# Modulation rows of a hybrid diffusion block moved from VectorE and GpSimd to 32-column strips on TensorE, with the convolution taps spread over fewer heads

## The chip, the cores and the metric

The kernel runs on the 8 NeuronCores of one Trainium2 chip, as one program with other data on each core. No core sends anything to another. The metric is the device time in microseconds of the slowest core. The median before is 718.73 us over 3 runs (717.96 to 720.81).

## The reference

One layer (`DEPTH` is 1) over 1024 latent tokens and 256 context tokens of width 1024. Two parts of it matter here.

```python
mx = silu(c) @ w_mod + b_mod                 # 1 x 6144: shift, scale, gate, twice
sh1, sc1, g1, sh2, sc2, g2 = split(mx, 6)
mc = silu(c_ctx) @ w_mod + b_mod             # of this only csh1, csc1 are used
hx = modulate(rmsnorm(x, g_norm1), sh1, sc1)
px = hx @ w_in                               # q, k, v, convolutions, gates
...
u = dwconv(a * sigmoid(g), conv_d) + conv_d_b        # 31 taps, 512 channels
y_cf = silu(layernorm(u, ln_g, ln_b)) @ w_d_out
...
x = x + g1 * (merged @ w_o)
x = x + g2 * swiglu(modulate(rmsnorm(x, g_norm2), sh2, sc2), ...)
```

`sh1` and `sc1` are wanted at the start. The other four products of `silu(c)` with `w_mod` (`sh2`, `sc2`, `g1`, `g2`, 4096 columns, 16 MB of weights) are wanted late: these are the **late rows**. The 31-tap convolution is the **taps**.

## The kernel before

Every core computes its own 128 latent tokens, and for them the keys and values of 896 tokens and the long convolution's input for all 1024. All weights stream from HBM as 107 chunks of 128 x 2048 floats (1 MB), in the fixed order of the table `CHUNKS`, by DMAs that SyncE (SP) issues **strictly in that order** (`chunk_load`, L474 to L495). A planner, `ring_plan`, gives each chunk a place in SBUF. In the first half there are only three places, and a chunk's DMA is issued when the last reader of the chunk before it in its place has signalled (`freed`). The chunks named ("late", 0) to ("late", 15) hold the late rows, two chunks for each of eight groups of 512 columns.

The stages, each in program order on every engine:

- **start**: `mod_rows` multiplies 8 chunks ("mod") by `silu(c)` on TensorE. The two vectors are a stationary operand of 128 x 2, and the chunk is the moving one.
- **u** (L717 to L738): eight steps `s` on TensorE of 48 matmuls each. GpSimd splits each half chunk into a high and a low part (`split`, L518), and VectorE convolves each result (`conv3`). Between steps TensorE makes filter blocks (`lag_block`, L688 to L695).
- **kv** (L741 to L770): keys, then values. Then the keys are turned (L628), the queries computed (`group`, L776), and `late_columns` brings late rows into columns.
- **own** (`own_chunk`, L823): the core's own columns of the projection, beside the Fourier part of the long convolution.
- **heads**: eight attention heads `h`. For each, TensorE does gate half 1 (L776), values of head h-1 (L888), scores (L868), gate half 2 and the turn of the weights (L628). VectorE takes the scores' maximum (L1581, `a_s`), does six rounds of taps in two times three (`cf_taps`, L1542, four instructions a round) around its copy `a_pt`, which `values` waits for.
- **branches, output projection, FFN**: split products of three matmuls each (L710 to L712), their high parts from ScalarE (L1041), their low parts from VectorE (L1624) and GpSimd (L620).

Late rows 0 to 7 and 14, 15 are summed on VectorE (`late`, L1356; four multiply-adds of 128 x 512 a chunk), 8 to 13 on GpSimd (`late`, L575; a multiply and an add for each of four). The result `macc` is a sum per partition, and TensorE sums over partitions with a matrix of ones (`late_columns`, `late_row`, L898).

Of the kernel before, what the change touches and what calls it, by code (L numbers as in the profile page):

```python
# [24 lines left out]
ALU = mybir.AluOpType  # L25
# [69 lines left out]
for _name, _n in (("g1", KT), ("g2", KT), ("qg", 1), ("kg", 1), ("ca", 3 * NB), ("chy", 9 * NB),  # L95
                  ("cd", CFK * NB), ("cdb", NB), ("lng", NB), ("lnb", NB), ("bmod", 6 * KT), ("c", 2 * KT),
                  ("fb", 3), ("freq", 1), ("eps", 1), ("edge", 8), ("turn", 9), ("back", 9), ("last", 8),
                  ("here", 4), ("halo", 2), ("lag", 9), ("dir", 9)):
# [63 lines left out]
def layer_program(nc, w, xc, xown, vec, mats, deltas, skip, filt, w4, bias, gbias, out):  # L162
    with ExitStack() as ctx:
# [8 lines left out]
        cs = sb("cs", [P, 2 * KT])  # L172
# [8 lines left out]
        kr = sb("kr", [P, 3, KEYT * HEADS])  # L181
# [25 lines left out]
        mrow = at("mrow", 58, [2, 4, HALF])  # L207
# [19 lines left out]
        macc = at("macc", 193, [P, DB])  # L227
# [9 lines left out]
        ksq = at("ksq", 158, [P, DB])  # L237

# [17 lines left out]
        macc2 = [at(f"macc2_{i}", kb, [P, DB]) for i, kb in enumerate((197, 158))]  # L256

        a_b = [at(f"a_b{i}", kb, [P, KEYS]) for i, kb in enumerate((14, 56))]
        late_t = at("late_t", 17.5, [P, DB])
# [7 lines left out]
        gb_row = at("gb_row", 169, [1, 4, DB])  # L267
# [46 lines left out]
        s_late = sem("s_late")  # L314
        s_lacc = sem("s_lacc")
        s_lsum = sem("s_lsum")
        s_lrow = sem("s_lrow")
        s_gate0 = sem("s_gate0")
        s_csg = sem("s_csg")
        s_cs = sem("s_cs")  # L320
# [103 lines left out]
        def read_by_pe(k):  # L424
            return k not in SPLIT_KINDS and k != "late"

        def freed(n):
# [4 lines left out]
            if kind == "late":  # L432
                return s_late, rank(n, lambda k: k == "late")
# [80 lines left out]
        def _(pool):  # L514
# [58 lines left out]
            steps = Steps(pool, s_pool)  # L573

            def late(m):  # L575

                g, kh = divmod(m - 8, 2)
                acc = macc2[g % 2]
                place = arrived(pool, "late", m)
                if kh == 0 and g >= 2:  # L580
                    pool.wait_ge(s_lsum, 4 + g - 1)
                for k in range(4):
                    wk, ck = place[:, k * DB:(k + 1) * DB], cs[:, 2 * (4 * kh + k):2 * (4 * kh + k) + 1]
                    if kh == 0 and k == 0:
                        ins = nc.gpsimd.tensor_scalar(acc[:, :], wk, ck, 0.0, ALU.mult, ALU.add)
                    else:
                        steps.done(nc.gpsimd.tensor_scalar(late_t[:, :], wk, ck, 0.0, ALU.mult, ALU.add))
                        ins = nc.gpsimd.tensor_tensor(acc[:, :], acc[:, :], late_t[:, :], ALU.add)
                    if k < 3:
                        steps.done(ins)  # L590
                if kh:

                    steps.done(ins)
                    if g == 0:
                        pool.wait_ge(s_gb, 16)
# [1286 lines left out]
```

## Time and profile before

| | before |
|---|---|
| median of 3 runs | 718.73 us (717.96 to 720.81) |
| span of the profiled execution, slowest core (core 3) | 691.3 us |
| spans of the eight cores | 682.6 to 691.3 us |
| TensorE busy | 576.7 us (83%) |
| VectorE busy | 491.8 us (71%) |
| GpSimd busy | 306.4 us (44%) |
| ScalarE busy | 223.2 us (32%) |
| HBM read | 122.69 MB |

The span runs from the first to the last instruction of a core. For the profiled execution no other time is given than this span; the median of the timed runs is 27.4 us above it, which is what lies around the instructions of a launch. The busy shares are averages over stages of which each has its own limit, so the stages have to be read one by one.

### The profile page before, as it was taken

The numbers are of one execution on the slowest core, as the hardware profiler recorded it, in microseconds if no ns is written. First come the engines' busy times: TensorE is split into PE (matmuls) and PEld (weight loads), VectorE is DVE, ScalarE is ACT, GpSimd is POOL, SyncE is SP. The second block draws the span as 40 slices with busy tenths as digits, with TensorE's granted clock in tenths as the row PEclk, the third lists the DMA queues.
The fourth block names the chain that finished last, engine by engine and source line by source line (L and its number), as shares of the span: only waits on it lengthen the run. The fifth ranks groups of instructions, "written<-read, shape, count | busy, mean of one in ns | idle before, by whom it ended". The sixth has DMA issues, their size and how long they took to land. (4 is left out here: it accounts for less than half of the span.)

```text
span 691.3 us, 6348 instructions; the slowest of 8 cores (682.6 to 691.3 us)
## 1 busy us (share of the span) xinstructions
PE 576.7 (83%) x2380; PEld 402.1 (58%) x2380; DVE 491.8 (71%) x587; ACT 223.2 (32%) x251; POOL 306.4 (44%) x173
## 2 busy tenths in 40 slices
PE   2797389599999999999966687579988786999997
PEld 0122268377677888778755343246547664777775
DVE  3659799977445069242999999996575978577773
ACT  1620232112111030233221032214336445676671
POOL 0009596222223234002777879950652830554442
PEclk9999599899999999999998897759997887999999
DMA  8987011003303310589720399707784969899910
GB/s 231 325 293 244 1 61 62 0 1 121 122 1 122 121 62 12 175 292 315 253 80 13 128 310 339 218 19 239 267 297 164 337 209 346 282 314 336 341 72 31
DMA packets 19875, 123.63 MB, mean 179 GB/s; under 512 B 2114, under 2 KB 3266, under 8 KB 6147
## 3 DMA queue, kind: packets, MB, share of 16 engines
q1 hardware_dynamic: 17968, 118.98, 51.3%
q10 hardware_dynamic: 1876, 4.24, 2.2%
q8 instruction: 19, 0.31, 0.2%
q14 instruction: 12, 0.10, 0.0%
HBM read 122.69 MB, written 0.52 MB: 178 GB/s over the span
## 5 line engine op out<-in xcount | busy, mean ns | idle before, releaser
L620 POOL TENSOR_TENSOR raw_lo<-raw,raw_hi 128x2048 fp32r<-128x2048 f32 x14 | 69.5, 4963 | 86.8 <-ACT raw_hi L1041 72.4
L1624 DVE TENSOR_TENSOR raw_lo<-raw,raw_hi 128x2048 fp32r<-128x2048 f32 x27 | 76.0, 2816 | 27.3 <-ACT raw_hi L1041 27.2
L1041 ACT ACTIVATE raw_hi<-raw 128x2048 fp32r<-128x2048 f32 x41 | 78.4, 1913 | 35.3 <-PE ps L712 35.3
L776 PE MATMUL ps<-raw,ho 128*128 128x512 f32 x144 | 73.1, 655 | 6.4 <-DVE own_t L1500 6.0
L710 PE MATMUL ps<-h_hi,whi 128*128 128x512 f32 x128 | 55.0, 430 | 26.5 <-DVE h_lo L1321 17.9
L1542 DVE SCALAR_TENSOR_TENSOR cfo<-cfm,v_sb,cfo 128x128 f32<-128x128 f32 x120 | 70.3, 659 | 0.2
L823 PE MATMUL ps<-ho,raw 128*128 128x130 f32 (+1 forms) x384 | 50.5, 291 | 11.3 <-DVE own_t L1500 8.2
L823 PEld LDWEIGHTS ps<-ho,raw 128*128 128x128 f32 x384 | 49.2, 198 | 17.1 <-issue 17.1
L523 POOL TENSOR_TENSOR zero<-zero 128x1 f32<-128x1 f32 x16 | 7.2, 447 | 114.1 <-PE ps L712 114.1
L776 PEld LDWEIGHTS ps<-raw,ho 128*128 128x128 f32 x144 | 28.9, 210 | 43.8 <-issue 36.3
L712 PE MATMUL ps<-h_hi,wlo 128*128 128x512 f32 x128 | 51.4, 402 | 0.0
L711 PE MATMUL ps<-h_lo,whi 128*128 128x512 f32 x128 | 51.3, 401 | 0.0
L710 PEld LDWEIGHTS ps<-h_hi,whi 128*128 128x128 f32 x128 | 25.1, 196 | 35.5 <-issue 27.0
L710 PE MATMUL ps<-whi,h_hi 128*128 128x512 f32 x112 | 44.2, 395 | 0.4 <-DVE o L1402 0.4
L712 PE MATMUL ps<-whi,h_lo 128*128 128x512 f32 x112 | 43.6, 389 | 0.0
L711 PE MATMUL ps<-wlo,h_hi 128*128 128x512 f32 x112 | 43.6, 389 | 0.0
L652 PE MATMUL ps<-raw,cs 128*2 128x512 f32 x64 | 32.0, 653 | 12.0 <-DMA raw<-in_w 12.0
L526 POOL TENSOR_TENSOR wlo<-raw,whi 128x1024 fp32r<-128x1024 f32 x16 | 41.1, 2571 | 1.3
L1041 ACT ACT_TABLE_LOAD x27 | 34.6, 1283 | 16.1 <-POOL accb L561 14.0
L710 PE MATMUL ps<-raw_hi,h_hi 128*128 128x512 f32 x88 | 36.8, 418 | 1.9 <-DVE h_lo L1687 1.9
L712 PE MATMUL ps<-raw_hi,h_lo 128*128 128x512 f32 x88 | 35.4, 402 | 0.0
L532 POOL TENSOR_TENSOR xr<-xr,rstd 128x1024 f32<-128x1024 f32 x4 | 13.2, 3314 | 50.2 <-DVE rstd L1261 50.2
(255 smaller groups left out, 1241.1 us busy)
## 6 DMA issues: line engine op xcount, KB each, us to landing
raw<-in_w SPq DMA_DIRECT2D x107, 1024.0 KB, 8.3
xr<-in_xc SPq DMA_DIRECT2D x8, 640.0 KB, 18.3
a_b<-in_bias ACTq DMA_DIRECT2D x8, 320.0 KB, 6.1
ho<-in_xc SPq DMA_DIRECT2D x1, 632.0 KB, 11.4
xo_t<-in_xown ACTq DMA_DIRECT2D x1, 512.0 KB, 11.3
out<-x1n SPq DMA_DIRECT2D x2, 256.0 KB, 2.0
m_sb<-in_mats ACTq DMA_DIRECT2D x1, 384.0 KB, 7.0
f_sb<-in_filt SPq DMA_DIRECT2D x1, 352.0 KB, 6.4
```

Source lines behind the costliest of these rows:

```text
L526: nc.gpsimd.tensor_tensor(wlo[:, s % 2, :], part, whi[:, s % 2, :].bitcast(F32), ALU.subtract).then_inc(s_split, 1)
L532: nc.gpsimd.tensor_tensor(xr[:, k, 0:T], xr[:, k, 0:T], rstd[:, 0:T], ALU.mult).then_inc(s_xp, 1)
L620: nc.gpsimd.tensor_tensor(raw_lo[SLOT[WHERE[kind, i]]][:, :], place[:, :], hi_place(kind, i)[:, :].bitcast(F32), ALU.subtract).then_inc(s_ ...
L652: mm = mmul(bank(ROW_BANK[g])[0:2, :], cs[:, 2 * kk:2 * kk + 2], place[:, k * HALF:(k + 1) * HALF], start=kk == 0, stop=kk == KT - 1)
L710: mmul(o, a_hi, b_hi, start=start, stop=False)
L711: mmul(o, a_hi, b_lo, start=False, stop=False)
L712: return mmul(o, a_lo, b_hi, start=False, stop=stop)
L776: mm = mmul(o, x[:, k0 + k, :], place[:, k * width:(k + 1) * width], start=start and k == 0, stop=stop and k == n - 1)
L823: mm = mmul(o, place[:, (KT * j + k) * P:(KT * j + k + 1) * P], ho[:, k, t0:t0 + width], start=k == 0, stop=k == KT - 1)
L1041: return nc.scalar.activation(o, i, f, **kw)
L1542: own.mark(stt(out=o, in0=x, scalar=wj, in1=o, op0=ALU.mult, op1=ALU.add))
L1624: tt(raw_lo[SLOT[WHERE[kind, i]]][:, :], place[:, :], hi_place(kind, i)[:, :].bitcast(F32), ALU.subtract).then_inc(s_lod, 1)
```

## The change

TensorE takes over all late rows. The vector is now kept in `csp`, 128 x 8 x 32, of which two columns of 32 hold numbers and the others zero. For each chunk `strips` issues four matmuls, one for each block of 128 rows, into four strips of 32 PSUM partitions of one bank: strip k takes `tile_position` (0, 32k). ScalarE copies the bank (`late_out`), and a second matmul, with a column `sel` that picks one row of each strip or with the ones, adds the four strips. `mod_rows` at the start uses the strips too. VectorE only adds the bias to what comes out (`late_take`, `gate_row`); for that the bias of the gate rows is loaded as 128 x 4 x 512 (1 MB), not as one row of 8 KB. The taps go eight rounds a head (twice four), and so end in head 3, not in head 5. The inverse transform (`inverse`), the layer norm's sums and the last gate row move to earlier places. The table of chunks and the places in SBUF are as before.

```diff
+            def strips(o, place, kh):
+                for k in range(4):
+                    s = slice(32 * k, 32 * k + 32)
+                    mm = mmul(o[s, :], csp[:, 4 * kh + k, :], place[:, k * HALF:(k + 1) * HALF], start=kh == 0,
+                              stop=kh == 1, tile_position=(0, 32 * k))
+                return mm
 def mod_rows(j):
-                for k in range(4):
-                    kk = 4 * kh + k
-                    mm = mmul(bank(ROW_BANK[g])[0:2, :], cs[:, 2 * kk:2 * kk + 2], place[:, k * HALF:(k + 1) * HALF],
-                              start=kk == 0, stop=kk == KT - 1)
-                mm.then_inc(s_used, 1)
+                strips(bank(ROW_BANK[g]), place, kh).then_inc(s_used, 1)
+            def late_rows(m):
+                g, kh = divmod(m, 2)
+                place = arrived(pe, "late", m)
+                if kh == 0 and g:
+                    pe.wait_ge(s_ltaken, g)
+                strips(bank(5 if g < 4 else 7), place, kh).then_inc(s_used, 1)
 def late_columns(g):
-                pe.wait_ge(s_lacc, g + 1)
+                pe.wait_ge(s_lcp, g + 1)
-                    mm = mmul(ps[:, o:o + 2], macc[:, i * P:(i + 1) * P], ones[:, 0:2], start=True, stop=True)
+                    mm = mmul(ps[:, o:o + 2], lrow[:, i * P:(i + 1) * P], vcol("sel", 0, 2), start=True, stop=True)
 # u stage, TensorE, end of step s
                 if s >= 2:
                     lag_block(s - 2 if s < 5 else 2 * s - 6)
-                if s == 6:
+                if s in (3, 4, 6, 7):
+                    late_rows((3, 4, 6, 7).index(s))
+                if s == 5:
                     late_columns(0)
 # behind kv, TensorE
-            late_columns(2)
+            late_rows(4)
+            late_rows(5)
             pe.wait_ge(s_kn, 1)
             for c in range(NB):
+                if c == 1:
+                    late_columns(2)
+                if c == 2:
+                    late_rows(6)
+                    late_rows(7)
 # heads, TensorE, end of head h
                 turn_weights(h)
-                if h == 2:
-                    late_row(0)
-                if h == 3:
+                if h == 0:
                     inverse()
+                if h == 1:
+                    late_rows(8)
+                if h:
+                    late_rows(8 + h)
 # heads, VectorE
-                cf_taps(3)
+                cf_taps(4)
...
-                cf_taps(3)
-                if h >= 6:
-                    late(8 + h, macc2[1])
+                cf_taps(4)
 # heads, GpSimd
             hi_lo(z_hi[Z_A][:, :, :], z_lo[Z_A][:, :, :], z[Z_A][:, :, :], s_zlop)
-            for m in range(8, 12):
-                late(m)
             for i in range(2):
                 place = arrived(pool, "branch", i)
...
-            late(12)
             pool.wait_ge(s_zhy, 1)
...
-            late(13)
 # who frees a late chunk
-            if kind == "late":
-                return s_late, rank(n, lambda k: k == "late")
             return s_used, rank(n, read_by_pe)
```

TensorE's order at the end of the u stage and the start of kv, before. `tap_t` is the filter block of `lag_block`, `whi` and `wlo` the split weights, and a name in brackets is a semaphore that the instruction waits for.

```order
L694 MATMUL ps<-tap_t,m_sb 128x512 [waits s_kdev,s_tap]
L695 MATMUL ps<-tap_t,m_sb 128x512
L710 MATMUL ps<-whi,h_hi 128x512 [waits s_cv,s_clo,s_split]
L711 MATMUL ps<-wlo,h_hi 128x512
L712 MATMUL ps<-whi,h_lo 128x512
```

The same place in the changed kernel:

```order
L663 MATMUL ps<-tap_t,m_sb 128x512 [waits s_kdev,s_tap]
L664 MATMUL ps<-tap_t,m_sb 128x512
L607 MATMUL ps<-raw_63,csp 32x512 [waits s_raw2]
L607 MATMUL ps<-raw_63,csp 32x512 x3
L691 MATMUL ps<-whi,h_hi 128x512 [waits s_cv,s_clo,s_split]
```

The four strips of ("late", 3) now stand ahead of the first key matmul, with a wait for the DMA of that chunk (`s_raw2`).

TensorE's order behind kv, before; `kraw` are the keys that are turned, and `raw_61`, `raw_62` in L776 the query chunks:

```order
L706 MATMUL ps<-m_sb,macc 128x2 [waits s_lacc]
L706 MATMUL ps<-m_sb,macc 128x2 x3
L628 MATMUL ps<-m_sb,kraw_106 128x128 [waits s_vev,s_kn]
...
L776 MATMUL ps<-raw_61,ho 128x512 [waits s_raw0]
L776 MATMUL ps<-raw_61,ho 128x512 x3
L776 MATMUL ps<-raw_62,ho 128x512 [waits s_raw1]
```

The same place in the changed kernel, with the turns between left out:

```order
L607 MATMUL ps<-raw_63,csp 32x512 [waits s_ltaken,s_raw2]
L607 MATMUL ps<-raw_63,csp 32x512 x3
L607 MATMUL ps<-raw_61,csp 32x512 [waits s_raw0]
L607 MATMUL ps<-raw_61,csp 32x512 x3
L593 MATMUL ps<-m_sb,kraw_106 128x128 [waits s_vev,s_kn]
...
L687 MATMUL ps<-v_sb,lrow 128x2 [waits s_lcp]
...
L607 MATMUL ps<-raw_62,csp 32x512 [waits s_ltaken,s_raw1]
L607 MATMUL ps<-raw_62,csp 32x512 x3
L607 MATMUL ps<-raw_63,csp 32x512 [waits s_raw2]
L607 MATMUL ps<-raw_63,csp 32x512 x3
...
L759 MATMUL ps<-raw_61,ho 128x512 [waits s_raw0]
```

Four late chunks stand between the last value matmul and the queries, where there was none, and the query chunks lie in the places that these four free.

## Rows read from the trace of the kernel before

**Rows 1.** The page: its first line.
```profile
span 691.3 us, 6348 instructions; the slowest of 8 cores (682.6 to 691.3 us)
```

**Rows 2.** Stretches: length; busy of PE, PEld, DVE, ACT, POOL; PE clock; DMA share, GB/s.
```profile
200.00:240.00 40.00, 39.60 (x167) 30.32 (x166) 9.68 (x17) 3.69 (x4) 10.78 (x9) 1.00 0.25 93
...
400.00:440.00 40.00, 32.35 (x100) 16.66 (x99) 39.69 (x70) 14.47 (x18) 34.21 (x33) 0.87 0.94 303
```

**Rows 3.** Timeline, TensorE, 160 to 290 us: its only row with a wait.
```profile
212.75 0.50 PE L710 MATMUL ps<-whi,h_hi 128*128 128x512 f32 x1 [0.40 <-DVE o L1402]
```

**Rows 4.** Timeline, TensorE, the start: start, length, instruction, count.
```profile
41.05 2.68 PE L675 MATMUL ps<-sqs,m_sb 128*128 128x512 f32 x6
...
51.64 7.03 PE L652 MATMUL ps<-raw,cs 128*2 128x512 f32 x16
```

**Rows 5.** Timeline of all engines and SP's queue, end of the u stage.
```profile
206.45 1.02 PE L688 MATMUL ps<-w_sb,f_h 128*128 128x512 f32 x2
...
208.62 0.79 PE L710 MATMUL ps<-whi,h_hi 128*128 128x512 f32 x1
...
210.46 0.80 SPq L495 DMA_DIRECT2D raw<-in_w  x2
...
215.26 2.33 DVE L1369 SCALAR_TENSOR_TENSOR macc<-raw,cs,macc 128x512 f32<-128x512 f32 x3 [1.24 <-DMA raw<-in_w]
```

**Rows 6.** Timeline, TensorE and ScalarE, behind kv.
```profile
288.64 0.95 PE L706 MATMUL ps<-m_sb,macc 128*128 128x2 f32 x8
288.84 3.54 ACT L1041 ACTIVATE v_tok<-ps 128x512 f32<-128x512 f32 x7 [29.25 <-PE ps L712]
...
302.40 4.55 PE L823 MATMUL ps<-ho,raw 128*128 128x158 f32 x32
```

**Rows 7.** Timeline, VectorE, heads 0, 3 and 7: the scores' maximum.
```profile
399.24 1.09 DVE L1581 CUSTOM_DVE_ANT_0 a_s<-ps,a_b 128x896 f32<-128x896 f32 x1
...
460.95 1.09 DVE L1581 CUSTOM_DVE_ANT_0 a_s<-ps,a_b 128x896 f32<-128x896 f32 x1
...
517.64 1.08 DVE L1581 CUSTOM_DVE_ANT_0 a_s<-ps,a_b 128x896 f32<-128x896 f32 x1
```

**Rows 8.** Timeline, VectorE, heads 2 and 3: twelve taps each.
```profile
433.46 19.68 DVE L1542 SCALAR_TENSOR_TENSOR cfo<-cfm,v_sb,cfo 128x128 f32<-128x128 f32 x12
...
468.05 3.24 DVE L1542 SCALAR_TENSOR_TENSOR cfo<-cfm,v_sb,cfo 128x128 f32<-128x128 f32 x12
```

**Rows 9.** Timeline, GpSimd, heads: first late chunk; splits of ("branch", 0) and ("branch", 1).
```profile
402.89 1.31 POOL L585 TENSOR_SCALAR macc<-raw,cs 128x512 f32<-128x512 f32 x1 [3.23 <-DMA raw<-in_w]
...
439.06 1.90 POOL L569 TENSOR_SCALAR raw_hi<-raw 128x2048 fp32r<-128x2048 f32 x1
...
447.52 4.49 POOL L571 TENSOR_TENSOR raw_lo<-raw,raw_hi 128x2048 fp32r<-128x2048 f32 x1
```

**Rows 10.** Timeline, TensorE, heads 3 to 5, and the turn behind branch A.
```profile
453.83 3.22 PE L888 MATMUL ps<-v_tok,a_pt 128*128 128x64 f32 x14 [12.98 <-issue]
456.98 3.35 PE L868 MATMUL ps<-kT,qT 64*128 64x512 f32 x4
460.26 6.26 PE L776 MATMUL ps<-raw,ho 128*128 128x512 f32 x8
...
473.95 1.77 PE L868 MATMUL ps<-kT,qT 64*128 64x512 f32 x4
475.65 3.70 PE L776 MATMUL ps<-raw,ho 128*128 128x512 f32 x8
...
484.99 1.77 PE L868 MATMUL ps<-kT,qT 64*128 64x512 f32 x4
486.69 1.12 PE L898 MATMUL ps<-macc,m_sb 128*128 128x512 f32 x2
...
533.38 0.60 PE L628 MATMUL ps<-m_sb,a_o 128*128 128x128 f32 x4
```

**Rows 11.** The chain that ended last, in the FFN.
```profile
600.69 0.86 PE ps L898 x2
```

More of the change, by code:

```diff
@@ L424, in read_by_pe @@
         def read_by_pe(k):
-            return k not in SPLIT_KINDS and k != "late"
+            return k not in SPLIT_KINDS
         def freed(n):
@@ L571, in hi_lo @@
                 nc.gpsimd.tensor_tensor(lo, whole, hi.bitcast(F32), ALU.subtract).then_inc(done, 1)
[L573 to L581, printed above, removed]
-                for k in range(4):
[L583 to L595, printed above, removed]
-                    ins = nc.gpsimd.tensor_tensor(acc[0:1, :], acc[0:1, :], gb_row[:, g, :], ALU.add)
-                ins.then_inc(s_late, 1)
-                pool.wait_ge(s_late, m + 1)
             pool.wait_ge(s_ownev, 3 * NB)
             hi_lo(z_hi[Z_A][:, :, :], z_lo[Z_A][:, :, :], z[Z_A][:, :, :], s_zlop)
-            for m in range(8, 12):
-                late(m)
             for i in range(2):
@@ L907, in inverse, with ln_sum @@
                 mm.then_inc(s_inv, 1)
-            def ln_sum(x, o, ready, done):
+            def ln_sum(x, ready, done):
                 pe.wait_ge(ready, 1)
-                pe.wait_ge(s_lrow, 2)
                 for c in range(NB):
-                    mm = mmul(bank(7)[:, o:o + P], ones, x[:, c, :], start=c == 0, stop=c == NB - 1)
+                    mm = mmul(bank(5)[:, 0:P], ones, x[:, c, :], start=c == 0, stop=c == NB - 1)
                 mm.then_inc(done, 1)
@@ L958, in _ @@
             branch(Z_A)
+            late_row(7)
             pe.wait_ge(s_ao, HEADS)
@@ L1060, in row_out, with late_out @@
                 act.wait_ge(s_used, 2 * g + 2)
-                copy(mrow[:, g, :], bank(ROW_BANK[g])[0:2, :]).then_inc(s_mrowc, 1)
+                copy(mrow[:, g, :], bank(ROW_BANK[g])).then_inc(s_mrowc, 1)
+            def late_out(g):
+                act.wait_ge(s_used, rank(WHERE["late", 2 * g + 1], read_by_pe))
+                if 0 < g < 4:
+                    act.wait_ge(s_lsum, g)
+                if g >= 6:
+                    act.wait_ge(s_lsum, g - 1)
+                if g < 4:
+                    copy(lrow[:, :], bank(5)).then_inc(s_lcp, 1)
+                else:
+                    copy(lrow2[g % 2][:, :], bank(7)).then_inc(s_lcp, 1)
             for k in range(KT):
@@ L1314, in _ @@
             ins.then_inc(s_mod1, 1)
+            nc.vector.memset(csp[:, :, 1:2], 0.0).then_inc(s_csl, 1)
             dve.wait_ge(s_mod1, 1)
@@ L1354, in tap, with late_take @@
                 ins.then_inc(s_tap, 1)
[L1356 to L1379 removed]
+            def late_take(g):
+                c = slice(4 * (g % 2), 4 * (g % 2) + 4)
+                dve.wait_ge(s_lsum, g + 1)
+                tt((aff2 if g >= 2 else sh2)[:, c], ps[:, 5 * HALF:5 * HALF + 8:2], vcol("bmod", 3 * KT + 4 * g, 4),
+                   ALU.add).then_inc(s_ltaken, 1)
             def by_block(x):
@@ L1449, in _ @@
             ins.then_inc(s_kn, 1)
-            for m in range(4, 8):
-                late(m, macc)
-            dve.wait_ge(s_lsum, 4)
-            own.mark(tt(sh2[:, :], ps[:, 5 * HALF:5 * HALF + 2 * KT:2], vcol("bmod", 3 * KT, KT), ALU.add))
-            tt(aff2[:, :], ps[:, 5 * HALF + 2 * KT:5 * HALF + 4 * KT:2], vcol("bmod", 4 * KT, KT),
-               ALU.add).then_inc(s_mod1, 1)
-            own.wait()
-            dve.wait_ge(s_mod1, 4)
+            late_take(2)
+            late_take(3)
+            dve.wait_ge(s_ltaken, 4)
             own.done(stt(out=aff2[:, :], in0=aff2[:, :], scalar=1.0, in1=vcol("g2", 0, KT), op0=ALU.add,
```

151 lines of the change are left out of this document (69 added, 82 removed).

## The prediction, made before the changed kernel had run

> **What bounds the kernel now.** I read the page first for the span (691.3 us on core 3, [rows 1]); the change is added up against this one execution, and the median of the runs is 27.4 us above it. Then the busy time by stretch, because no engine is the bound throughout: from 200 to 240 us TensorE is busy 39.6 of 40 us at full clock and VectorE 9.7; from 400 to 440 us VectorE is busy 39.7 and TensorE 32.4, with DMA at 0.94 [rows 2]. Then TensorE's timeline: from 160 to 288 us it has one wait, of 0.40 us [rows 3]. So in the u and kv stages every microsecond given to TensorE is a microsecond of the kernel, and what VectorE gets rid of there is worth nothing. In the heads it is the reverse: twelve taps take 19.68 us in head 2 and 3.24 us in head 3 [rows 8]. The slow twelve lie beside GpSimd, which works without a break from 402.9 us and splits two chunks from 439.06 to 452.0 [rows 9]. VectorE hardly moves while GpSimd is in such an instruction, and TensorE stands 12.98 us behind it and starts again at half clock [rows 10].
>
> **The price of one late chunk on TensorE: S.** No strips are in this trace. The nearest rows are `mod_rows`: 16 instructions for two chunks take 7.03 us [rows 4], so a chunk costs 3.5 us in 8 instructions (each matmul is two) of 0.44 us. If strips gain nothing, S is 3.5. It can't be below two instructions' 0.88 us, say 1.0 with the issue. Between them: the two instructions of one strip use the same cells and stand one behind the other, so only the second of a strip and the first of the next can run together. That is five steps of 0.44, S = 2.2. I take 2.2, as it follows from the order in which the instructions stand.
>
> The Trainium skill (TensorE: Matmul & The Clock Gate, Part 3 on packing small matmuls) has three column tiles run 2.38 times as fast as one by one, and says that matmuls start and end in program order. Carried to four tiles its ratio is 3.2, an estimate from that page, and would make S 1.1; the start in order is what gives five steps when each matmul is two instructions. The row has neither, and no run here shows it yet.
>
> **The change part by part.**
>
> *Start, +1.* `mod_rows` gets shorter, but the sums behind it (2.68 us, [rows 4]) wait for VectorE's squares and not for it, so nothing is gained. TensorE does less just before them and may be at half clock: between 0 and +2.7. One small memset ahead of the scales is 0.1. I take 1.
>
> *Late rows 0 to 3, +4S = 8.8.* They stand at the ends of steps 3, 4, 6 and 7, where nothing covers them. Their copies (ScalarE) and bias adds (VectorE) lie beside a full TensorE step, so they cost nothing. If ScalarE were late, its filter copies would be, and TensorE's next block with them.
>
> *A new wait for ("late", 3), +8.0.* This chunk goes to the place of the first key chunk. SP may issue it only when GpSimd has split that chunk's second half, and GpSimd begins this when step 7's matmuls end, at 206.7. SP issues at 210.46, and VectorE's wait for it ends at 215.26; TensorE is through with step 7 at 208.62 [rows 5]. VectorE had little behind this wait. Now the whole kv stage stands behind it: 215.26 - 208.62 = 6.6 us, and each row before it moves both ends alike. TensorE then starts cold. After the long wait of head 2 a gate half took 6.26 us for 3.70 [rows 10], 2.6 us lost; for this wait I take 1.8. The 0.40 of [rows 3] is covered: 6.6 + 1.8 - 0.4 = 8.0, between 0 (should the chunk come early) and 9.
>
> *Behind kv, +6.7.* Before, 13.8 us lie between the end of the values (288.64) and the first own chunk (302.40) [rows 6]. Now, counted from 288.64: rows 4 and 5 end at 4.4, the first turns (0.8) at 5.2. `late_columns(2)` waits for ScalarE, which copies `v_tok` for 3.54 us and then the bank (0.6), by 5.0; columns end at 6.0, the second turns at 6.8. Rows 6 and 7 end at 11.2, the third turns at 12.0, two query groups of 3.45 at 18.9, turns and columns at 20.5. The query chunks follow rows 4 and 6 into their places: issue to landing is 4.8 us [rows 5] and a further chunk 3.5 (1.05 MB at 303 GB/s, [rows 2]), so they land at 10.5 and 14.0, in time. 20.5 - 13.8 = 6.7. With S = 1.0 the chunks set the pace and it is 4.1; with 3.5, 11.9.
>
> *Own stage, 0.* It shifts as a whole.
>
> *Heads, -8.7.* GpSimd loses its late rows, so taps run at 3.24/12 = 0.27 us, and half a head's 16 take 4.3 us. A head on TensorE is 484.99 - 473.95 = 11.0 us from scores to scores [rows 10], and two halves of taps with VectorE's other work fit into it: TensorE sets the pace, with S on top. From 399.24 [rows 7]: head 0 takes 12.0 (the inverse moved here is about 1); head 1 11.0 + 2S = 15.4, so 426.6. Head 2 is the exception. GpSimd now goes straight to ("branch", 0), which SP issues only behind ("late", 11), whose place row 8 frees at the end of head 1. With late 8 landed at 402.9 [rows 9] and 3.5 us a chunk, eight more chunks and the 1 MB of biases new on ScalarE's queue, that is about 432. Its two splits and the small one of `z` block VectorE for 14.8 us. Some taps of head 2 are done by then, the rest are not, TensorE waits again and starts cold: the maximum of head 3 comes at 451, against 460.95 [rows 7]. Head 3 is 14.5 + S (cold), 467.9; head 4 has late row, layer sum and strips, 12.8 + S, 482.9; head 5 11.0 + S, 496.1; head 6 11.9 + S, 510.2, against 517.64 [rows 7]. From there 8.1 to branch A, and A warm 5.5: 523.8, with the last late row 524.7, against 533.38 [rows 10]. That is -8.7. The layer norm's correction, which now lies in head 5 with GpSimd idle, is in it. With S = 1.0 it is about -16.3, with 3.5 +3.7.
>
> *Branches to the end, -0.9.* The chunks of the branches land behind the gates as before, a few us ahead of need. Only the late row in the FFN is off the chain (0.86, [rows 11]).
>
> **Sum:** 1 + 8.8 + 8.0 + 6.7 - 8.7 - 0.9 = +14.9 us. On the profiled span that is 706.2, on the median 718.7 + 14.9 = **733.6 us**. With S = 3.5: 1 + 14 + 8 + 11.9 + 3.7 - 0.9 = +37.7, 756.4 us. With S = 1.0: 1 + 4 + 8 + 4.1 - 16.3 - 0.9 = -0.1, 718.6 us.
>
> By the Trainium skill's ratio (S 1.1) the sum would be about 720; by [rows 4] as they stand, 756.
>
> **The rivals.**
>
> 1. *Strips gain nothing*, 756 us. For it: no row shows two matmuls at a time, and four strips want four times the moving data at once. Against it: they use different cells and different PSUM partitions. The Trainium skill (TensorEngine Tiling (Array Packing), Key Properties) adds that a change of tiling mode drains the engine; each late chunk would have two. No row prices that, and it speaks for the upper side.
> 2. *Strips overlap fully*, 718.6 us, no change that can be told. For it: different cells. Against it: each matmul is two instructions on the same cells. The ratio of the Trainium skill named above (TensorE: Matmul & The Clock Gate, Part 3) stands nearest to this one.
> 3. *The heads gain more: faster.* Place: head 2. If GpSimd's splits did not stop the taps (or fell where VectorE is idle), head 3's maximum would come 10.6 us sooner and TensorE would stay warm, 2.6 more. That is -13.2: 720.4 with S = 2.2, about 705 with S = 1.0. A gain over 0.5% needs S below about 1.8, since a microsecond of S is worth 12.5 of the sum. Against it: the same splits cost the same in the rows before [rows 8, 9], and the table of chunks is not changed.
>
> **How the numbers follow.** Forecast (S near 2.2) 0.38, rival 1 0.22, rival 2 0.20, rival 3 0.17, something else 0.03. The range goes from 707 (most of rival 3) to 758 (rival 1): about 0.19 lies outside. The forecast's own range is 724 to 742. 0.5% (3.6 us) is about what a measurement of this kernel can tell from no change. Faster: 0.12 of rival 3 and 0.08 of rival 2, 0.20. Same: 0.07 of rival 2 and 0.05 of rival 3, 0.12. Slower: the rest, 0.68.
>
> **What the changed profile would show.** The pace of the strips: eight instructions of a chunk in 2.2 us, with starts in pairs. A wait of TensorE of about 6.6 us for the DMA ahead of the first key matmul, and half clock behind it. The own stage begins about 24.5 us later than at 302.40. The maxima of the heads in steps of 12, 15, 25, 17, 15, 13, 14. No GpSimd instruction between `z_lo` and the split of ("branch", 0), and taps at 0.27 us but for those beside the two splits. The prediction is wrong if S is far from 2.2, if ("late", 3) lands before step 7 ends, or if the heads take under 100 or over 120 us from the first maximum to the last (118.4 before, 111 by the steps above).

## The result, and the profile after

The changed kernel takes **729.12 us** (median of 13 runs, 722.80 to 743.99) against 718.62 us for the kernel before beside it (13 runs): ratio **1.0126, 95% interval 1.009 to 1.0163**, about 9 us slower (the ratio leaves disturbed runs out). Forecast were 733.6 us and +14.9. The side was right. Two inputs of the sum, the price S of a strip chunk and the length of the heads before, were wrong by more than 10 us each, in opposite directions.

First the page of the changed kernel: its first line, the engines, and the group of its strips (busy, mean ns of one; idle before, and what ended it).

```profile
span 727.0 us, 6513 instructions; the slowest of 8 cores (713.9 to 727.0 us)
...
PE 610.7 (84%) x2508; PEld 430.5 (59%) x2508; DVE 425.8 (59%) x546; ACT 227.5 (31%) x259; POOL 254.6 (35%) x125
...
L607 PE MATMUL ps<-raw,csp 128*32 128x512 f32 x192 | 32.6, 770 | 25.6 <-DMA raw<-in_w 23.2 <-ACT rstd L1026 2.4
```

This execution took 728.8 us, so 1.8 us lie around the span, not the 27.4 I had read off before. With these 1.8 us the profiled execution of [rows 1] took 693.1 us, about 26 us less than the median of its kernel. What makes executions differ is the granted clock. Below are three cores of one later trace of the kernel before (`before_third`): span and mean granted clock, then two windows of core 0 and two of core 6 (columns as in [rows 2]).

```profile
core 0: 714.9 us, clock 0.847
...
core 2: 692.3 us, clock 0.894
...
core 6: 682.0 us, clock 0.926
```
```profile
140.00:300.00 160.00, 160.00 (x567) 122.45 (x566) 73.71 (x112) 19.67 (x25) 41.09 (x33) 0.81 0.19 73
...
620.00:700.00 80.00, 80.00 (x315) 65.82 (x314) 54.16 (x33) 48.46 (x39) 37.88 (x9) 0.81 0.71 238
```
```profile
140.00:300.00 160.00, 158.09 (x656) 119.16 (x655) 83.02 (x121) 25.63 (x35) 41.01 (x33) 1.00 0.26 92
...
620.00:680.00 60.00, 54.85 (x241) 42.99 (x239) 39.09 (x28) 34.16 (x29) 27.09 (x6) 1.00 0.52 177
```

There are two dense stretches of TensorE, the u and kv stages and the FFN. In each of them a core has 1.00 or 0.81 throughout: core 6 has 1.00 in both, core 2 has 0.81 in the FFN (10 us more), core 0 has it in both (33 us more). A run lasts as long as its slowest core, so its time is largely a draw. I therefore compare cores whose mean granted clock is above 0.915, which have 1.00 in both stretches (in `one_strip`, where three cores just above 0.915 had 0.81 in the FFN, above 0.93). That gives far more numbers with far less scatter. The runs were made on several chips, so each row has the kernel before that ran beside it:

| kernel | median us (runs) | before beside it | cores above 0.915: mean span (n) |
|---|---|---|---|
| before, all its runs | 707 to 719 by chip | | 684.3 (211) |
| changed | 729.1 (13), 727.9 (8) | 718.6, 717.6 | 696.1 (34) |
| late3_behind_kv0 | 714.0 (6) | 715.8 | 688.6 (28) |
| six_taps | 723.4 (6) | 715.8 | 696.8 (20) |
| one_strip | 754.5 (6) | 715.8 | 727.7 (12) |
| splits_after_taps | 705.6 (13) | 707.1 | 681.8 (76) |
| splits_on_act_dve | 706.8 (14) | 707.1 | 681.6 (80) |
| both_mended | 699.9 (6) | 707.1 | 674.3 (32) |
| before_splits_moved | 699.7 (6) | 707.1 | 672.4 (34) |
| early_on_vector | **690.2** (7) | 717.6 | **662.1** (36) |
| all_splits_off_pool | 693.4 (6) | 717.6 | 666.2 (26) |

At equal clock the change costs 11.8 us. Where it lies is read from two cores with the same number and 1.00 in both stretches: core 6 of `before_third` and core 6 of the second run of the changed kernel (`changed_again`, span 691.6).

| step (time from the span's start) | before | changed | difference | forecast | forecast with S = 1.0 |
|---|---|---|---|---|---|
| first key matmul | 207.82 | 220.88 | +13.1 | +17.8 | +13.0 |
| first own chunk | 302.02 | 320.01 | +4.9 | +6.7 | +4.1 |
| first maximum | 398.83 | 416.85 | 0.0 | 0 | 0 |
| branch A | 515.29 | 528.04 | **-5.3** | -8.7 | **-16.3** |
| end | 682.0 | 691.6 | -3.1 | -0.9 | -0.9 |
| sum | | | +9.6 | +14.9 | -0.1 |

(Core 7 of the same two traces gives +13.6; its wait for the late chunk is 8.40 us and not 6.04. The forecast for the heads ran on to the turn behind branch A: 7.4 of its 8.7 us lie before the last maximum, the rest belongs to the row "end".)

**The start and the two windows of [rows 2].** Core 4 of the changed kernel: the sums that answer to [rows 4], and the mod chunk behind them, in TensorE's timeline; then the windows.

```profile
39.35 5.13 PE L644 MATMUL ps<-sqs,m_sb 128*128 128x512 f32 x6 [3.58 <-DVE sqs L1305]
44.41 1.07 PE L607 MATMUL ps<-raw,csp 128*32 128x512 f32 x8
```
```profile
200.00:240.00 40.00, 31.98 (x105) 19.65 (x104) 12.09 (x22) 4.29 (x5) 7.12 (x6) 0.76 0.17 53
400.00:440.00 40.00, 29.49 (x143) 22.52 (x143) 38.81 (x39) 4.54 (x8) 33.17 (x15) 0.84 0.17 61
```

The sums are at half clock now (5.13 us for 2.68): TensorE stood idle for 3.58 us just ahead of them, where it had `mod_rows` before. From 200 to 240 us TensorE, full before, lacks 8 us: the new wait, below.

**The strips.** The same core, TensorE's timeline (start, length): two late chunks, then one.

```profile
459.08 1.92 PE L607 MATMUL ps<-raw,csp 128*32 128x512 f32 x16
...
473.02 1.06 PE L607 MATMUL ps<-raw,csp 128*32 128x512 f32 x8
```

Eight instructions take 1.06 us, so S is about 1.0 and not 2.2. Four strips run side by side although each matmul is two instructions.

**The new wait.** The same core, from the last filter block to the first key matmul:

```profile
225.93 1.23 PE L664 MATMUL ps<-tap_t,m_sb 128*128 128x512 f32 x2
235.17 1.93 PE L607 MATMUL ps<-raw,csp 128*32 128x512 f32 x8 [8.02 <-DMA raw<-in_w]
237.03 0.80 PE L691 MATMUL ps<-whi,h_hi 128*128 128x512 f32 x1
237.63 0.63 PE L692 MATMUL ps<-wlo,h_hi 128*128 128x512 f32 x1
```

As forecast, TensorE stands before ("late", 3) and starts again at half clock: 1.93 us for the eight instructions, which take 1.26 on this core in the u stage (there at 0.81), and 0.63 for a key matmul that takes 0.43 at 238.90. In [rows 3] there was 0.40 of waiting.

**Behind kv.** TensorE of `changed_again`, core 6, between the last value and the first own chunk; it answers to [rows 6].

```profile
301.17 1.92 PE L607 MATMUL ps<-raw,csp 128*32 128x512 f32 x16
303.02 0.98 PE L593 MATMUL ps<-m_sb,kraw 128*128 128x128 f32 x7
305.35 1.05 PE L687 MATMUL ps<-v_sb,lrow 128*128 128x2 f32 x8 [1.35 <-ACT lrow L1026]
306.26 0.96 PE L593 MATMUL ps<-m_sb,kraw 128*128 128x128 f32 x7
307.16 1.92 PE L607 MATMUL ps<-raw,csp 128*32 128x512 f32 x16
...
314.90 3.70 PE L759 MATMUL ps<-raw,ho 128*128 128x512 f32 x8 [1.47 <-DMA raw<-in_w]
```

Each part of the forecast chain is there, the wait for ScalarE's copy (1.35) and for the query chunk (1.47) too.

**The heads.** VectorE, then GpSimd, then VectorE's instructions in two of those stretches (busy, count), all on core 4 of the changed kernel.

```profile
481.06 1.09 DVE L1570 CUSTOM_DVE_ANT_0 a_s<-ps,a_b 128x896 f32<-128x896 f32 x1 [1.82 <-issue]
...
482.45 16.69 DVE L1529 SCALAR_TENSOR_TENSOR cfo<-cfm,v_sb,cfo 128x128 f32<-128x128 f32 x16
...
499.84 3.24 DVE L1529 SCALAR_TENSOR_TENSOR cfo<-cfm,v_sb,cfo 128x128 f32<-128x128 f32 x12
...
508.72 1.09 DVE L1570 CUSTOM_DVE_ANT_0 a_s<-ps,a_b 128x896 f32<-128x896 f32 x1 [5.45 <-PE ps L857]
```
```profile
481.40 1.90 POOL L565 TENSOR_SCALAR raw_hi<-raw 128x2048 fp32r<-128x2048 f32 x1 [38.14 <-DMA raw<-in_w]
483.39 4.53 POOL L567 TENSOR_TENSOR raw_lo<-raw,raw_hi 128x2048 fp32r<-128x2048 f32 x1
487.89 1.94 POOL L565 TENSOR_SCALAR raw_hi<-raw 128x2048 fp32r<-128x2048 f32 x1
489.91 4.50 POOL L567 TENSOR_TENSOR raw_lo<-raw,raw_hi 128x2048 fp32r<-128x2048 f32 x1
```
```profile
483.40:487.90 4.50, 4.50 (x2) 1.00 1.00 353
...
496.40:499.20 2.80, 2.77 (x12) 0.50 0.99 407
```

GpSimd has nothing from `z_lo` to the splits (38.14 us of waiting), as forecast, and the taps are quick, but the collision of [rows 8, 9] is still there, one head later (on 15 of the 16 cores of the two traces; on core 2 of `changed_again` it is in head 2, 24.6 us): in 4.50 us of a GpSimd subtraction VectorE has two taps in hand, and behind the splits 12 in 2.80. The step of this head is 27.7 us between neighbours of 13.1.

### The profile page after: what moved, and what is told of

Same layout as the page of the kernel before. It is cut to its first block, busy times and chain, and to the rows that moved or that the text cites. A ratio compares the mean times of both kernels' runs of the same rounds, so it can differ in the third digit from the quotient of the medians.

```text
span 727.0 us, 6513 instructions; the slowest of 8 cores (713.9 to 727.0 us)
## 1 busy us (share of the span) xinstructions
PE 610.7 (84%) x2508; PEld 430.5 (59%) x2508; DVE 425.8 (59%) x546; ACT 227.5 (31%) x259; POOL 254.6 (35%) x125
## 4 chain that ended last, share of the span: by engine, by line
PE 58%; DVE 21%; DMA 2%; issue 2%; ACT 2%; POOL 0%; DVEq 0%; ACTq 0%; POOLq 0%
PE ps L691 12%; PE ps L692 12%; PE ps L693 12%; PE ps L759 6%; DVE cfo L1529 3%; DVE acca L1514 2%; PE ps L812 2%; PE ps L593 2%; DMA raw<-in_w 2%; PE ps L607 2%; DVE mrg L1631 2%; PE ps L857 2%; PE ps L881 1%; DVE pa L1511 1%; DVE own_t L1486 1%
## 5 line engine op out<-in xcount | busy, mean ns | idle before, releaser
L759 PE MATMUL ps<-raw,ho 128*128 128x512 f32 x144 | 68.6, 621 | 6.7 <-DVE own_t L1487 4.3
L692 PE MATMUL ps<-h_lo,whi 128*128 128x512 f32 x128 | 54.4, 425 | 0.0
L607 PE MATMUL ps<-raw,csp 128*32 128x512 f32 x192 | 32.6, 770 | 25.6 <-DMA raw<-in_w 23.2
L691 PE MATMUL ps<-whi,h_hi 128*128 128x512 f32 x112 | 48.0, 429 | 0.0
L692 PE MATMUL ps<-wlo,h_hi 128*128 128x512 f32 x112 | 47.1, 421 | 0.0
L693 PE MATMUL ps<-whi,h_lo 128*128 128x512 f32 x112 | 47.1, 421 | 0.0
L1529 DVE SCALAR_TENSOR_TENSOR cfo<-cfm,v_sb,cfo 128x128 f32<-128x128 f32 x120 | 44.6, 449 | 0.1
L691 PE MATMUL ps<-raw_hi,h_hi 128*128 128x512 f32 x88 | 40.0, 455 | 1.9 <-DVE h_lo L1676 1.9
L1026 ACT ACT_TABLE_LOAD x27 | 34.6, 1283 | 14.4 <-POOL accb L557 12.3
L692 PE MATMUL ps<-raw_lo,h_hi 128*128 128x512 f32 x88 | 38.9, 442 | 0.0
L693 PE MATMUL ps<-raw_hi,h_lo 128*128 128x512 f32 x88 | 38.8, 441 | 0.0
## 6 DMA issues: line engine op xcount, KB each, us to landing
xo_t<-in_xown ACTq DMA_DIRECT2D x1, 512.0 KB, 10.5
```

Source lines behind the costliest of these rows:

```text
L607: mm = mmul(o[s, :], csp[:, 4 * kh + k, :], place[:, k * HALF:(k + 1) * HALF], start=kh == 0, stop=kh == 1, tile_position=(0, 32 * k))
L691: mmul(o, a_hi, b_hi, start=start, stop=False)
L692: mmul(o, a_hi, b_lo, start=False, stop=False)
L693: return mmul(o, a_lo, b_hi, start=False, stop=stop)
L759: mm = mmul(o, x[:, k0 + k, :], place[:, k * width:(k + 1) * width], start=start and k == 0, stop=stop and k == n - 1)
L1026: return nc.scalar.activation(o, i, f, **kw)
```

## Experiments

**1. Scatter, and what lies around the span.** The kernel before, unchanged.

> The kernel before, unchanged, for a second trace of it and for the scatter between two copies of one kernel: ratio 1.00 within 0.3%. Reading A: its first profiled execution (span 691.3 us, granted clock 0.923 to 0.935) was an unusual one, and most executions have spans near 717 us and a granted clock near 0.88, as most executions of the changed kernel have; then about 2 us lie around the span and not 27. Reading B: 27 us lie around the span of every execution; then this trace again shows a span near 691 and granted clock 1.00 from 160 to 320 us. The changed kernel's own trace (span 727.0, time 728.8) speaks for A.

Ratio 0.998 (0.9905 to 1.0056). Reading A holds: in 12 runs 1.8 us lie between the slowest core's span and the time. But its trace had 1.00 from 160 to 320 us as well (spans up to 694.8), so a typical execution has not "spans near 717" on all cores: one core in three or four is there, and one is enough.

**2. The price of a chunk when nothing overlaps.** The copies and sums behind the strips, not shown, then take 32 rows too.

```diff
-                    s = slice(32 * k, 32 * k + 32)
-                    mm = mmul(o[s, :], csp[:, 4 * kh + k, :], place[:, k * HALF:(k + 1) * HALF], start=kh == 0,
-                              stop=kh == 1, tile_position=(0, 32 * k))
+                    mm = mmul(o[0:32, :], csp[:, 4 * kh + k, :], place[:, k * HALF:(k + 1) * HALF],
+                              start=kh == 0 and k == 0, stop=kh == 1 and k == 3, tile_position=(0, 0))
```

> The changed kernel, but all four matmuls of a late or mod chunk go one after the other through the first strip of 32 columns into the same 32 rows of PSUM (the sums behind them then take those 32 rows), so that none can run beside another. It prices S and tests the sum. In the changed kernel eight instructions of a chunk take 1.06 us at full clock, 1.26 at 0.81 and 1.93 at half. My theory: without the overlap they take 3.5 us at full clock, four times as long per pair of instructions (0.87 us), and 7 at half clock; the whole becomes 20 to 35 us slower than the changed kernel (my sum says 15 for late rows 0 to 7, counting what the query chunks cover, up to 20 in the heads where TensorE sets the pace, and nothing at the start). Rival 1 (overlap is not what makes the strips short, the narrow stationary tile is): still 1.1 to 1.5 us a chunk and the same time. Rival 2 (the heads have slack, VectorE or DMA sets their pace): S is 3.5, but only 10 to 15 us slower.

31.6 us more than the changed kernel (727.7 for 696.1), inside the 20 to 35 of my theory. On its core 2 a chunk in the u stage takes

```profile
163.41 3.62 PE L606 MATMUL ps<-raw,csp 128*32 128x512 f32 x8
```

against 1.06: four strips together are 3.4 times as fast as one by one. The prediction worked out, as an estimate from the Trainium skill (TensorE: Matmul & The Clock Gate, Part 3 on packing small matmuls), 3.2 and S = 1.1; the measurement agrees with that and not with my five steps. The sum's dependence on S holds less well. Its two ends (S = 1.0 and 3.5) lie 37.8 us apart, 15.1 us for one us of S, which for 3.62 - 1.06 gives 38.7; measured are 31.6, or 12.3 for one. The 12.5 that rival 3 names is the slope below S = 2.2 only. Above the kernel before, this version is 43.4 us slower (727.7 for 684.3), where rival 1 had 37.7.

**3. The wait ahead of the keys.** Late chunk 3 is multiplied behind the first kv step.

```diff
-                if s in (3, 4, 6, 7):
-                    late_rows((3, 4, 6, 7).index(s))
+                if s in (3, 4, 6):
+                    late_rows((3, 4, 6).index(s))
...
+                    if part == 0 and sub == 0:
+                        late_rows(3)
```

> The changed kernel, but the late chunk 3 is multiplied behind the first of the eight kv steps (part 0, sub 0), not at the end of step 7, so that the first key matmul no longer stands behind its DMA. In the changed kernel's trace TensorE waits 8.02 us for this chunk and starts again at half clock (its 8 instructions take 1.93 us for 1.26). My theory (the wait is a real loss): the wait of 8.0 us goes, with it about 1 us of slow start; 7 to 9 us less, ratio to the kernel before near 1.001, with the chunk's 1.0 to 1.3 us still paid. Rival (the wait only moves: what follows kv, the query or own chunks, is then late, since DMA sets the pace): under 3 us less, with a new DMA wait of TensorE between 320 and 360 us. Second rival: the pause is worth something to the granted clock afterwards; then the kv stage runs at a lower clock than in the changed kernel, and the gain is under 5 us.

688.6 for 696.1: 7.5 us less, inside the 7 to 9 of my theory. On its core 0 the key matmuls begin at 212.74 and the chunk is multiplied at full clock, without a wait:

```profile
225.28 1.06 PE L607 MATMUL ps<-raw,csp 128*32 128x512 f32 x8
226.28 0.50 PE L691 MATMUL ps<-whi,h_hi 128*128 128x512 f32 x1
```

The own stage begins at 313.0 there, 7 us ahead of the 320.01 above, so nothing moved to the query chunks.

**4. Eight taps or six.**

```diff
-                cf_taps(4)
+                cf_taps(3)
...
-                    if h == 4:
+                    if h == 6:
                         ln_sum(cfo, s_cf, s_l1)
```

> The changed kernel, but with six taps a head again, three on either side (the layer sums then in heads 6 and 7, and not 4 and 5). My theory, after the trace: eight taps a head make VectorE's head no longer than TensorE's once GpSimd has no late rows (16 of them take 4.3 us), and they bring the layer norm two heads forward, where it is not waited for anyway. So six taps give the same time within 3 us, unless more of them now lie beside the splits of branch 0 and 1 (12 there cost 12, not 16): then up to 4 us faster. Rival (eight taps are what the heads gain by): the norm's correction, its Silu and the split of that branch come late for TensorE behind branch A, and it is 5 us or more slower than the changed kernel.

696.8 for 696.1, the same within what it can tell. In the traces (core 0 here, core 6 of `changed_again`) two effects cancel: from the first maximum to the last 102.0 us for 104.5, since 12 taps lie beside the splits (13.05 us) and not 16 (14.65); and from branch A to TensorE's last matmul 162.4 for 159.2, since the norm now comes two heads later. That second part is what I had as -0.9 and is -3.1. So the eight taps are worth 3 us behind the heads and give them back inside.

**5. Rival 3, tested: the splits away from the taps.** First by time only, then by engine.

```diff
             hi_lo(z_hi[Z_A][:, :, :], z_lo[Z_A][:, :, :], z[Z_A][:, :, :], s_zlop)
+            pool.wait_ge(s_cf, 1)
             for i in range(2):
```

> The changed kernel, but GpSimd begins the splits of branch chunks 0 and 1 only when VectorE has done all its taps (a wait on the signal behind the last of them). It tests rival 3 of the prediction: that the heads would gain 10 to 13 us if these splits did not lie beside the taps. In the changed kernel, core 4, the 16 taps beside the splits take 16.69 us where 16 take 4.3 otherwise, and the step of head 3 is 27.7 us between neighbours of 13.1. Theory A (taps are what is lost): head 3 takes 13 to 14 us, the splits fall into head 4 where VectorE has little to do, and the kernel gets 8 to 13 us faster than the changed one. Theory B (GpSimd's splits stop whatever VectorE does): the maximum, the copy of the weights and the layer norm of head 4 or 5 wait instead, the long step moves from head 3 to head 4, and the time stays within 4 us of the changed kernel.

681.8 for 696.1: **14.3 us less**, a little over the 8 to 13 of theory A; the prediction had priced this at 13.2. Theory B, that the long step would only move, fell. On core 1 GpSimd's splits stand in head 4, and this is what VectorE does beside one of them:

```profile
465.75 4.53 POOL L567 TENSOR_TENSOR raw_lo<-raw,raw_hi 128x2048 fp32r<-128x2048 f32 x1
```
```profile
466.96 1.09 DVE L1571 CUSTOM_DVE_ANT_0 a_s<-ps,a_b 128x896 f32<-128x896 f32 x1 [3.28 <-PE ps L858]
...
468.35 0.68 DVE L1561 TENSOR_TENSOR modr<-ps,modr 128x512 f32<-128x512 f32 x1
468.95 0.68 DVE L1586 SCALAR_TENSOR_TENSOR cfo<-ps,cfo 128x512 f32<-128x512 f32 x1
```

None is slowed: each reads one operand from PSUM. The taps read both from SBUF. The Trainium skill (SBUF — State Buffer, Who interferes with whom) says this: a VectorE instruction with two SBUF inputs contends with a GpSimd instruction that reads SBUF; one with at most one such input does not, outside the 2-port modes; and whichever issues first holds the shared ports for its whole instruction while the other is blocked. The trace agrees: two taps in the 4.50 us of a GpSimd subtraction above, and here 0.68 us for each instruction with an operand in PSUM beside one of 4.53.

```diff
     if kind == "branch" and i < 4:
-        return "pp"
+        return "pp" if i >= 2 else "ad"
...
+                if h in (4, 5):
+                    chunk_hi("branch", h - 4)
...
+                if h in (4, 5):
+                    chunk_lo("branch", h - 4)
```

> The changed kernel, but branch chunks 0 and 1 are split as chunk 4 is: ScalarE copies the high part and VectorE subtracts, in heads 4 and 5, and GpSimd has nothing to do with them. Theory A (the long step of head 3 is GpSimd's splits and nothing else): it falls from 25.6 to 27.7 us to about 13, VectorE's two subtractions cost some 2 us each in heads where it idles 5 to 8 us, and the last maximum comes 11 to 14 us sooner after the first (93 to 96 us for 107). Over the whole kernel 8 to 13 us less than the changed kernel, with cores at equal clock compared. Rival (what is won is given back behind the heads, since the branch and FFN chunks come no sooner: DMA is at 0.98 and 1.00 in the FFN): the heads are shorter by 11 to 14, but the stretch from branch A to the end is longer by more than half of that, and the whole gains under 6.

681.6, the same gain by the other way. From the first maximum to the last its eight cores take 90.8 to 93.2 us; expected were 93 to 96. The subtraction costs VectorE 2.29 us in an idle place, half of what GpSimd needs, and sixteen taps are back at 4.29; this is core 2:

```profile
459.74 4.29 DVE L1528 SCALAR_TENSOR_TENSOR cfo<-cfm,v_sb,cfo 128x128 f32<-128x128 f32 x16
...
481.67 2.29 DVE L1558 TENSOR_TENSOR raw_lo<-raw,raw_hi 128x2048 fp32r<-128x2048 f32 x1 [1.91 <-ACT raw_hi L1023]
```

Nothing was given back behind the heads: from branch A to TensorE's last matmul it is 159.1 to 159.3 us on the six cores at full clock, as in the changed kernel (159.2). Each of these two alone wipes out what the change cost: ratios to the kernel before of 0.9975 (0.9915 to 1.0035) and 0.9964 (0.9908 to 1.002).

**6. Both waits taken away** (the edits of 3 and of the second part of 5).

> The changed kernel with both of its waits taken away: late chunk 3 multiplied behind the first kv step, and branch chunks 0 and 1 split on ScalarE and VectorE in heads 4 and 5. If both gains are real and independent it is the sum: 7 to 8 us from the first (measured, cores at equal clock) and 8 to 13 from the second, so 15 to 21 us below the changed kernel and 3 to 9 us below the kernel before. Rival: DMA sets the end of the heads and the FFN, and of the two gains only the larger is left: 8 to 13 below the changed kernel, no faster than before within 0.5%.

674.3: 21.8 us below the changed kernel, where the two apart give 7.5 + 14.5 = 22.0. They are independent, and together a little over the 15 to 21 expected. It is 10.0 below the kernel before.

**7. The same cure for the kernel before.**

> The kernel before, with branch chunks 0 and 1 split on ScalarE and VectorE in heads 4 and 5 and GpSimd's late rows left as they are. It asks what in the heads belongs to the splits and what to the late rows, since in the trace of before the long step (28 us, head 2) has late rows and splits in it. If the splits alone made the long step: head 2 falls to 16 to 18 us (as head 1 beside late rows, 10 to 18), heads shorter by 8 to 12 us. If GpSimd's late rows do as much: GpSimd goes straight on with late 12 where the splits were, and the heads are shorter by under 6 us. In both cases it is slower in the heads than the changed kernel with the same edit, by 5 us or more; that difference is what the change itself gives there.

672.4, 11.9 below the kernel before and 2 below `both_mended`. Head 2, 27 to 30 us before, takes 12.9 to 17.1 on the eight cores (15.1 on core 0, from 430.65 to 445.75): the splits made the long step. The heads take 96.1 to 100.2 us; with the change and the same cure it was 90.8 to 95.0. So what the change itself gives in the heads, by taking GpSimd's late rows from beside the taps, is about 5 us, against 18.0 that it costs ahead of them (about 10.5 with late chunk 3 moved).

**8. The version that this points to.** Late rows 0 to 7 stay on VectorE as before, rows 8 to 15 go to TensorE in strips, eight taps, splits 0 and 1 moved. Of the diff only the u stage is shown.

```diff
-                if s in (3, 4, 6, 7):
-                    late_rows((3, 4, 6, 7).index(s))
...
+                if s in (3, 4, 6, 7):
+                    late((3, 4, 6, 7).index(s))
```

> What the experiments point to: late rows 0 to 7 stay on VectorE as in the kernel before (multiplied and summed there, in the u stage and behind kv, with two-column mod rows), only rows 8 to 15 go to TensorE in strips, eight taps a head, and branch chunks 0 and 1 are split on ScalarE and VectorE. The price of the first half of the change (12.4 us up to the first key matmul and 3.8 behind kv, measured) is then not paid, and the heads keep the shorter form (91.8 us from first to last maximum, for 108 to 111). My theory: these are independent, so that it ends 5 to 7 us ahead of the kernel before with its splits moved (median span at a clock above 0.915: 672.5) and 17 to 19 us ahead of the kernel before (683.8): 664 to 668 us. Rival: DMA sets the end (the FFN's chunks come no sooner): no better than 670, the gain of the heads coming back between branch A and the end.

662.1 on cores above 0.915, a little better than the 664 to 668 expected: 22.2 us (3.2%) below the kernel before, and 34 below the changed one. All 36 such cores lie between 658.1 and 666.6, all 211 of the kernel before between 679 and 698. The median is 690.2 for 717.6. Expected was a lead of 5 to 7 us on `before_splits_moved`, measured is 10.3. About 5 of it lie in the heads; the other 5 lie behind them, where my theory had nothing: from branch A to TensorE's last matmul the eight cores take 158.7 to 159.3 us here and 161.4 to 166.5 there. First and last maximum of core 2, 90.8 us apart:

```profile
398.57 1.09 DVE L1579 CUSTOM_DVE_ANT_0 a_s<-ps,a_b 128x896 f32<-128x896 f32 x1
...
489.41 1.09 DVE L1579 CUSTOM_DVE_ANT_0 a_s<-ps,a_b 128x896 f32<-128x896 f32 x1 [7.34 <-issue]
```

**9. Chunks 2 and 3 as well.** ScalarE and VectorE split them behind the last head and behind the first half of branch A.

```diff
-        return "pp" if i >= 2 else "ad"
+        return "ad"
```

> The same, and branch chunks 2 and 3 split on ScalarE and VectorE as well, behind the heads. In the traces GpSimd's splits of these two take 13 us (546.7 to 559.8 in the changed kernel, core 4) beside branch A, and VectorE is busy 36 of 40 us from 560 to 600 there. Theory A (VectorE stands still beside these as beside the first two): 3 to 8 us faster than the kernel with only chunks 0 and 1 moved. Theory B (there VectorE has nothing that TensorE waits for, and its own two subtractions of 2 us now stand ahead of what it must do): within 2 us, or up to 4 us slower.

666.2, 4.1 us slower than with 0 and 1 alone: theory B, at its edge. All of it lies behind the heads (162.5 to 163.7 us from branch A to TensorE's last matmul, for 158.7 to 159.3). TensorE's longest wait for a low part from VectorE grew; core 1 of `early_on_vector`, then of this kernel:

```profile
517.19 0.77 PE L695 MATMUL ps<-raw_hi,z_hi 128*128 128x512 f32 x1 [4.28 <-DVE raw_lo L1561]
```
```profile
525.03 0.77 PE L691 MATMUL ps<-raw_hi,z_hi 128*128 128x512 f32 x1 [9.06 <-DVE raw_lo L1559]
```

So here TensorE does wait for VectorE's subtractions, and it now has two more of them to do.

**10. The changed kernel again, and the kernel before for its trace.**

> The changed kernel, unchanged, beside its descendants and in the same runs as the kernel before. In its first 13 runs only 4 cores had a mean granted clock above 0.915 (spans 691.7 to 700.1), and most ran from 140 to 300 us at 0.81; the kernel before has 684 us on such cores. Reading A (the cost of the change is its own and the rest is the clock): cores above 0.915 again have spans of 692 to 700 us, 12 us above the kernel before, whatever part of the cores is at 0.81 on this chip. Reading B (the changed kernel draws the lower clock more often than the one before): on this chip too most of its cores run at 0.81 from 140 us on, where under a third of the cores of the kernel before do.

Reading A for the price: its 30 cores above 0.915 average 696.1, as the first four did. Of its 64 cores (8 runs) 33 had 0.81 in the u and kv stages, of the 112 of the kernel before on this chip 45, as far as their spans and mean clocks tell it. Whether the change itself makes 0.81 likelier I leave open.

> The kernel before once more for its trace alone. Cores whose mean granted clock is near 0.855 took 30 us longer than those at 0.93 in its runs, while the changed kernel and its descendants lose only 20 to 21 us on such cores. If one core of this trace has the lower clock from 140 us on, I expect it to last to about 345 us in this kernel, through the own stage, where TensorE has its first pause of some length, and not only to 300, where the changed kernel pauses behind the values; the 8 to 10 us are then in the own stage. If no core has it, the run says nothing on this.

Wrong: core 0 had 0.81 from 140 to 300 us and then, in the own stage,

```profile
300.00:340.00 40.00, 38.51 (x218) 31.11 (x217) 12.47 (x26) 12.54 (x21) 0.00 (x0) 0.99 0.68 219
```

The 30 us are two stretches at 0.81, not one longer one. The changed kernel pays the same for them: its cores at 0.85 to 0.87 average 724.9, those of the kernel before 713.8, again 11 us apart.

## Why the prediction was right on the side and how far its steps held

- **S = 2.2: wrong, it is 1.0 to 1.06** (experiment 2). I let the two instructions of one strip queue behind each other while the other strips stood idle. Everything multiplied by S came out too large: 8.8 for four rows where 1.0 each is 4, and 6.7 behind kv where 4.9 was measured. "S is far from 2.2" was the first of the signs by which I would be wrong, and it came.
- **The new wait, +8.0: right** in place, cause, size and slow start (6.04 and 8.40 us on two cores at full clock; 7.5 us when taken away).
- **Start +1, own 0: right**, +1.2 (u stage from 81.09, for 79.88) and 0.0.
- **Heads: the base was wrong.** The new kernel's heads were forecast well: my steps give 111.0 us from first to last maximum with S = 2.2 and 7.6 less, 103.4, with S = 1.0; measured are 104.5. But the 118.4 of [rows 7] was core 3's; the seven others have 107.6 to 110.9, and core 6 of `before_third` has 109.8. Core 3's last head was 6 us longer for the very reason that I knew from head 2. Its layer norm, two operands in SBUF, met the split of branch chunk 2; here VectorE on core 3, GpSimd on core 3, and VectorE on core 0 of the kernel before:

```profile
508.62 1.75 DVE L1259 SCALAR_TENSOR_TENSOR lnt<-lnt 128x128 f32<-128x128 f32 x1 [0.51 <-ACT lnt L1041]
510.41 4.57 DVE L1260 TENSOR_TENSOR lnt<-lnt 128x128 f32<-128x128 f32 x1
```
```profile
510.32 4.51 POOL L571 TENSOR_TENSOR raw_lo<-raw,raw_hi 128x2048 fp32r<-128x2048 f32 x1
```
```profile
506.05 0.29 DVE L1259 SCALAR_TENSOR_TENSOR lnt<-lnt 128x128 f32<-128x128 f32 x1 [0.51 <-ACT lnt L1041]
506.38 0.29 DVE L1260 TENSOR_TENSOR lnt<-lnt 128x128 f32<-128x128 f32 x1
```

  The last head was caught like this on core 2 too (16.4 us for 11.9), and on one core of `before_again` (22.1). So the heads gain 5.3 us and not 16.3 at the true S. This error (the time came out 11 us too low) and that of S (15 us too high) nearly cancel: with S right and the base wrong I would have said "no change", rival 2's 718.6. That the forecast of +14.9 lies so near the measured 9 to 12 us is luck.
- **The collision:** forecast for head 2 to 3 with a step of 25, measured 25.6 and 27.7 in head 3. The chunk landed 34.7 us behind the first maximum on core 6 (32.8 forecast; the terms named, nine loads of 3.5 us after 402.9, add up to 434 and not 432, which is 35), but the shorter heads had reached head 3 by then.
- **Behind the heads, -0.9: too small**, -3.1; the earlier norm counts there (experiment 4).
- **27.4 us around the span: wrong**, 1.8. It did not enter the difference.
- **Rivals.** 1 (strips gain nothing) is refuted by 1.06 against 3.62. The changes of tiling that it feared are hardly to be seen: the next full matmul starts 1.00 us behind the first instruction of a chunk (experiment 3, 225.28 to 226.28). 2 had the right S and the wrong time. 3 had the right mechanism and price, 14.3 us for 13.2, but the kernel as changed keeps the collision.

## What to carry to other kernels

Before a gain is taken from a stage of the slowest core, read that stage on several cores: its length may come from a collision that most of the others did not have. Work that an idle engine does for nothing is not made cheaper by a quicker engine that is full; the early rows cost 18 us on TensorE (7.5 of it an avoidable wait) and nothing on VectorE, where the first maximum of experiment 8 comes at 397 to 401 us, in the kernel before at 398 to 403; the late ones gained where both engines were tight. And where the clock differs between cores, compare cores at equal clock: runs of one kernel scattered over 20 us and more, the means of its cores at equal clock agreed within 1.2 us (683.9 to 685.1).

## What the runs showed of the hardware

- A VectorE instruction with both operands in SBUF, begun just behind a GpSimd subtraction, lasts as long as that (4.57 beside 4.51 us, alone 0.29); with one operand in PSUM it takes its usual 0.68.
- Four 32-column strips of fp32 matmuls run almost fully side by side: 1.06 us for 3.62, 3.4 times as fast.
- The granted clock goes to 0.81 in pairs of cores for a whole dense stretch, and the next stretch can have the other level: in `before_third` core 0 has 0.81, then 0.99 from 300 to 340 us, then 0.81 again, and core 2 has 1.00 and then 0.81. The Trainium skill (TensorE: Matmul & The Clock Gate, Part 1) has the whole die at 13/16; the level agrees with the rows (0.81), but in `before_third` cores 0 and 1 had 0.81 from 140 to 300 us while cores 2 and 3 of the same die had 1.00. Here the measurement decides.
